# Gate projection of a delta layer: pairs of weight items, 512 moving columns, one PSUM bank per token tile

### What does this kernel compute?

```python
def gated_deltanet(u, w_in, conv_w, a_log, dt_bias, norm_gain, w_out):
    proj = u @ w_in
    qkv = jax.nn.silu(causal_dwconv(proj[..., :GDN_QKV_DIM], conv_w))
    z = proj[..., GDN_QKV_DIM:GDN_QKV_DIM + GDN_VAL_DIM].reshape(B, S, GDN_V_HEADS, GDN_HEAD_V)
    ...
    o = chunk_gated_delta_rule(q, k, v, g, beta)
    o = rms_norm_2(o, norm_gain) * jax.nn.silu(z)
    return o.reshape(B, S, GDN_VAL_DIM) @ w_out
```

### What does the change do?

An item now holds 512 columns of `z` for four of the eight input tiles, so that two items, an even one and the odd one behind it, make up 512 columns. A product moves 512 weight columns instead of 256, and there are 192 instead of 384; an item is 24 products: 12 for t = 0, then 12 for t = 1. Bank 3 now holds token tile 0 and bank 7 token tile 1, through both items of a pair. The sum for t = 0 is complete at half of the odd item (`z_rows`), that for t = 1 at its end. Gate i with even i now reads bank 3 after half of item i + 1; gate i with odd i reads bank 7 after item i. PE may start t = 0 of the next pair after the even gate and t = 1 after the odd gate. ACT's order is now split of item 3, gate 0, gate 1, split of item 4, split of item 5, gate 2, the decay exponentials, gate 3, split of item 6, split of item 7, gate 4, gate 5. The products of an item wait for `w_hi` first and for `w_lo` at the third product. The stretches of products keep their share of the work: 3, 69, 99, and in `solve_first` 6, 5, 3, 3, 2, 1, 1 (21 in all). The host packs the columns accordingly; the number and size of the items stay.

```diff
@@ -1091,26 +1091,32 @@
-            z_chunks = [0]
+            z_products = [0]
 
             def z_part(n):
 
-                for c in range(z_chunks[0], z_chunks[0] + n):
-                    i, t, kk = c // 16, c % 16 // 8, c % 8
-                    if c % 16 == 0:
-                        pe.wait_ge(w_lo_done, FIRST["gdn_z"] + i + 1)
-                        if i < 2:
-
-                            pe.wait_ge(a_decays, i + 1)
+                for c in range(z_products[0], z_products[0] + n):
+                    i, t, kk, part = c // 24, c % 24 // 12, 4 * (c // 24 % 2) + c % 12 // 3, c % 3
+                    if c % 24 == 0:
+                        high_ready(FIRST["gdn_z"] + i)
+                    if c % 24 == 2:
+                        low_ready(FIRST["gdn_z"] + i)
+                    if i % 2 == 0 and kk == 0 and part == 0:
+                        if i == 0:
+
+                            pe.wait_ge(a_decays, t + 1)
                         else:
 
-                            pe.wait_ge(z_used, i - 1)
-                    last = exact(bank[3 + 4 * (i % 2)][:, 256 * t:256 * t + 256],
-                                 weights(FIRST["gdn_z"] + i, 256 * kk, 256 * kk + 256),
-                                 left(kk, 128 * t, 128 * t + 128), kk == 0, kk == 7, True)
-                    if c % 16 == 15:
+                            pe.wait_ge(z_used, i - 1 + t)
+                    w, a = weights(FIRST["gdn_z"] + i, 512 * (kk % 4), 512 * (kk % 4) + 512), left(kk, 128 * t, 128 * t + 128)
+                    a, w = ((a[0], w[0]), (a[1], w[0]), (a[0], w[1]))[part]
+                    last = nc.tensor.matmul(bank[3 + 4 * t][:, :], a, w, start=kk == 0 and part == 0,
+                                            stop=kk == 7 and part == 2)
+                    if c % 24 == 23:
                         last.then_inc(item_done, 1)
-                z_chunks[0] += n
+                    elif c % 48 == 35:
+                        last.then_inc(z_rows, 1)
+                z_products[0] += n
@@ -1218,10 +1224,10 @@
-                z_part(2)
+                z_part(3)
                 rows(15)
                 turn_sums()
-                z_part(46)
+                z_part(69)
@@ -1383,16 +1389,16 @@
                 prod_32(0, 0)
                 prod_32(0, 1)
-                z_part(4)
+                z_part(6)
                 inv_32(0, 0)
                 inv_32(0, 1)
+                z_part(5)
+                prod_64(0, 0)
                 z_part(3)
-                prod_64(0, 0)
+                prod_64(0, 1)
+                z_part(3)
+                inv_T_32(0, 0)
                 z_part(2)
-                prod_64(0, 1)
-                z_part(2)
-                inv_T_32(0, 0)
-                z_part(1)
                 inv_T_32(0, 1)
                 z_part(1)
                 inv_T_64(0, 0)
@@ -1457,7 +1463,7 @@
-            z_part(66)
+            z_part(99)
             solve_first()
@@ -1899,8 +1905,13 @@
             def z_gate(i):
-                act.wait_ge(item_done, FIRST["gdn_z"] + i + 1)
-                nc.scalar.activation(z_silu[:, i, :], bank[3 + 4 * (i % 2)][:, :], ACT.Silu).then_inc(z_used, 1)
+                t = i % 2
+                if t == 0:
+                    act.wait_ge(z_rows, i // 2 + 1)
+                else:
+                    act.wait_ge(item_done, FIRST["gdn_z"] + i + 1)
+                nc.scalar.activation(z_silu[:, i - t:i - t + 2, 256 * t:256 * t + 256],
+                                     bank[3 + 4 * t][:, :].rearrange("p (n c) -> p n c", n=2), ACT.Silu).then_inc(z_used, 1)
@@ -2024,8 +2035,11 @@
             for i in range(5):
-                z_gate(i)
+                if i % 2:
+                    z_gate(i)
                 split(FIRST["gdn_z"] + 3 + i)
+                if i % 2 == 0:
+                    z_gate(i)
                 if i == 2:
                     decays_out(0, 0)
                     decays_out(0, 1)
@@ -3204,7 +3218,7 @@
-    items += _column_items(gdn[:, :6144]) + _wide_items(a["gdn_w_out_2"][0])
+    items += _column_items(gdn[:, :4096]) + _wide_items(gdn[:, 4096:6144]) + _wide_items(a["gdn_w_out_2"][0])
```

More of the change, by code:

```diff
@@ L341, in two_blocks @@
         r_out, r_out_read = sem("r_out"), sem("r_out_read")
-        z_used, rest_copied = sem("z_used"), sem("rest_copied")
+        z_used, z_rows, rest_copied = sem("z_used"), sem("z_rows"), sem("rest_copied")
         o_last = sem("o_last")
```

### What did one profiled run look like?

How to read it: one execution, slowest core, us unless ns; L and a number is a source line. 1 busy time by engine, 2 the same in 40 slices (tenths; PEclk the granted TensorE clock), 3 DMA queues, 4 the chain that set the end, 5 groups by cost and what they waited for, 6 DMA issues and landing times.

```text
span 1322.1 us, 21965 instructions
## 1 busy us (share of the span) xinstructions
PE 1294.6 (98%) x8296; PEld 1146.4 (87%) x8296; DVE 980.7 (74%) x1629; ACT 727.2 (55%) x1173; POOL 100.7 (8%) x95
## 2 busy tenths in 40 slices
PE   8999999999999999999999999999999999999998
PEld 6888889998888888987888888899998888888887
DVE  6877777767687777787676667799897965766666
ACT  5444446666554443775655555677553544655553
POOL 1000000000000000120000000013102820000000
PEclk9999999999999999999999999999999999999999
DMA  8655545720356555414355555455431133555552
GB/s 304 213 204 189 189 168 176 255 96 1 131 203 210 189 190 188 148 61 145 111 198 190 190 189 191 156 171 176 164 107 55 66 100 134 181 191 190 190 191 96
DMA packets 30601, 214.80 MB, mean 162 GB/s; under 512 B 3649, under 2 KB 3777, under 8 KB 5185
## 3 DMA queue, kind: packets, MB, share of 16 engines
q1 hardware_dynamic: 30096, 212.23, 45.8%
q0 software_dynamic: 432, 1.57, 0.4%
HBM read 212.74 MB, written 1.05 MB: 162 GB/s over the span
## 4 chain that ended last, share of the span: by engine, by line
PE 86%; DVE 7%; ACT 3%; issue 2%; DMA 1%; POOL 0%; SPq 0%; POOLq 0%; DVEq 0%; ACTq 0%
PE bank L508 24%; PE bank L669 23%; PE bank L503 19%; PE bank L705 5%; PE bank L496 5%; PE bank L884 1%; ACT w_hi L1486 1%; DVE w_lo L2212 1%; DVE w_lo L2220 1%; PE bank L934 1%; PE bank L903 1%; PE bank L561 1%; PE bank L1125 1%; DVE aT L2446 1%; DMA raw<-weights 1%
## 5 line engine op out<-in xcount | busy, mean ns | idle before, releaser
L2212 DVE TENSOR_TENSOR w_lo<-raw,w_hi 128x2048 fp32r<-128x2048 f32 x150 | 346.4, 2311 | 114.6 <-ACT w_hi L1486 114.2
L1486 ACT ACTIVATE w_hi<-raw 128x2048 fp32r<-128x2048 f32 x198 | 377.7, 1909 | 70.0 <-PE bank L705 34.9
L669 PE MATMUL bank<-aT,w_hi 128*128 128x512 f32 x1424 | 340.6, 391 | 0.6 <-DVE aT L2239 0.5
L669 PEld LDWEIGHTS bank<-aT,w_hi 128*128 128x128 f32 x1424 | 263.6, 188 | 54.5 <-DVE aT L2239 1.4
L508 PEld LDWEIGHTS bank<-aT,w_lo 128*128 128x128 f32 x1664 | 212.4, 191 | 7.0
L508 PE MATMUL bank<-aT,w_lo 128*128 128x256 f32 x1664 | 215.9, 283 | 0.0
L503 PE MATMUL bank<-w_hi,hT_hi 128*128 128x512 f32 x400 | 157.2, 393 | 0.0
L508 PE MATMUL bank<-w_lo,hT_hi 128*128 128x512 f32 x400 | 152.9, 392 | 3.8 <-DVE w_lo L2220 3.8
L705 PE MATMUL bank<-w_hi,hT_lo 128*128 128x512 f32 x322 | 125.8, 391 | 0.0
L503 PE MATMUL bank<-w_hi,aT 128*128 128x256 f32 (+1 forms) x736 | 119.0, 313 | 0.4 <-DVE aT L2239 0.2
L2220 DVE TENSOR_TENSOR w_lo<-raw,w_hi 128x1024 fp32r<-128x1024 f32 x97 | 117.9, 1218 | 0.0
(11 more groups left out here) (394 smaller groups left out, 1731.3 us busy)
## 6 DMA issues: line engine op xcount, KB each, us to landing
raw<-weights SPq DMA_DIRECT2D x198, 1024.0 KB, 4.9
post_gain<-post_gains POOLq DMA_DIRECT2D x3, 512.0 KB, 4.4
residual<-x SPq DMA_DIRECT2D x2, 512.0 KB, 4.1
raw<-weights SPq DMA_DIRECT2D x2, 512.0 KB, 7.1
out<-residual SPq DMA_DIRECT2D x2, 512.0 KB, 2.6
par<-params SPq DMA_DIRECT2D x1, 809.0 KB, 11.3
con<-consts SPq DMA_DIRECT2D x1, 520.0 KB, 10.9
con<-consts SPq DMA_DIRECT2D x1, 64.0 KB, 4.2
```

Of the source, the lines that this page charges most:

```text
L669: nc.tensor.matmul(to[part][:, :], w, aT[:, k, :, :].rearrange("p a c -> p (a c)"), start=k == 0, stop=False)
L1486: nc.scalar.activation(w_hi[:, i % 3, :], raw[:, i % 3, :], ACT.Copy).then_inc(w_hi_done, 1)
L2212: nc.vector.tensor_tensor(w_lo[:, i % 3, :], raw[:, i % 3, :], w_hi[:, i % 3, :].bitcast(f32), ALU.subtract).then_inc(w_lo_done, 1)
```

### How long did it take before?

| | us |
|---|---|
| median of three runs | 1323.09 |
| lowest and highest run | 1321.48, 1325.58 |
| profiled execution, its own time | 1323.89 |
| profiled execution, span from first to last instruction | 1322.1 |
| TensorE busy in the span | 1294.6 |
| VectorE busy in the span | 980.7 |
| ScalarE busy in the span | 727.2 |

### What did the forecast say?

PE and DVE were taken to run nearly abreast, DVE last by 0.17 us at the first block step. Late DVE +0.7, block-step fill -0.3, clock +1.2 make +1.6: 1323.09 becomes 1324.7 us, range 1321.2 to 1326.6.

### What happened to the run time?

The kernel needs nearly the same time, 0.14% more.

The changed kernel takes 1326.03 us (median), the kernel before 1324.14 us in the runs made beside it: a ratio of 1.0014 with a 95% interval of 1.0008 to 1.0021, so 1.9 us more (1.1 to 2.8). That is inside the 0.3% called no change, on the slow side of zero, and the forecast was +1.6 us. The profiled execution took 1326.24 us for a span of 1324.4. One of the 20 executions of the changed kernel took 2587.12 us, for a reason that isn't known, and the ratio leaves it out.

What follows compares the result with a forecast made beforehand.

Steps and rivals of the forecast that it cites:

- The spacing: PE's gate products: 512-column products follow each other every 0.226 us, against 0.120 for 256, so PE gains 2.6 us.
- Rival (5): Gate products: 512 columns cost twice 256, 0.240 us, PE gains nothing and gate 2 comes later; +1.7 us, chance 0.02.
- The tie: At the first block step, `prod_32(0, 0)`: DVE's transpose came last, only 0.17 us after PE could have begun.
- Rival (4): Ahead of the block steps: PE decides all along and its matmul gain counts in full; -2.6 us, chance 0.08.
- DVE's waits: Ahead of DVE's weight splits near 972 and 977: waits of 0.69 and 0.62 us vanish, DVE 1.3 us ahead.
- The seventh split: On ACT behind gate 2, exponentials, table loads and gate 3: comes late, leaving DVE and `prod_32(0, 0)` 0.7 us later.
- Rival (3): ACT gets to the seventh split in time, so DVE keeps its 1.3 us lead; -1.6 us, chance 0.13.
- PE's waits: PE stands from 984.9 to 985.6 for gate 3's bank, then 2.3 us ahead of `prod_32(0, 0)`.
- The block steps: Gate products filling between block steps go from 42 at 0.120 to 21 at 0.226 us: -0.3 us in sum.
- The clock: Behind PE's wait at the first block step the clock falls to 0.50, costing 1.2 us, between 0 and 1.7.
- Rival (2): At the first block step: DVE comes last but the clock stays at 1.00; +0.4 us, chance 0.27.
- rival (6): From 1002 through the block steps the clock stays low, until the output projection; +4.6 us or above, chance 0.06.

Runs made afterwards that it cites:

- e3: Changed kernel with each product of 512 columns issued as two of 256, same order, banks and gates; 1325.34 us, ratio 1.0012 to the kernel before.
- e6: Kernel before, with ACT's split of the next weights put ahead of every gate; 1323.74 us, ratio 0.9996.
- e7: Kernel before, with 21 of the 48 products of the sixth gate item left out; 1325.08 us, ratio 1.0011.
- e1: Changed kernel, with the decay exponentials ahead of gate 2 on ACT instead of behind it; 1322.28 us, ratio 0.9985 to the kernel before.
- e4: Changed kernel, with token tile 1 of the third pair summed in spare bank 6 instead of bank 7; 1326.16 us, ratio 1.0026 to the kernel before.
- e2: Changed kernel, with eight unread 512-column products put into PE's wait ahead of the first block step; 1323.38 us, ratio 1.0000 to the kernel before.
- e5: Kernel of e1, with four gate products moved from among the block steps to ahead of the first; 1320.03 us, ratio 0.9967 to the kernel before.
- e8: Changed kernel, with 9 of the 24 products of its sixth gate item left out; 1328.97 us, ratio 1.0042 to the kernel before.

### Why was the prediction right, and where its terms were off?

**The spacing** was forecast at 0.226 us and is 0.227. Rival (5), that 512 columns save PE nothing, falls with that. Only the spacing could tell: rival (5) priced the time at +1.7 us, 0.1 from the forecast, and e3, which is its case, came out at +1.6.

**The tie** of DVE and PE at `prod_32(0, 0)` is shown by e6 (DVE 0.39 us sooner, the block step 0.17 us and no more) and by e7 (2.5 us less PE work, 0.15 us sooner). Rival (4), PE's gain in full, falls with it.

**DVE's waits** went as forecast, and the fourth to sixth splits followed on the elimination steps, with 0.21 us left of the first wait: DVE began its sixth split 1.12 us sooner, counted from the first gate product, for a forecast of 1.3.

**The seventh split.** Rival (3), that ACT gets to it in time, falls. The steps on ACT, as forecast and as measured: gate 2 to 980.2 and 980.6, exponentials to 983.7 and 984.1, gate 3 from 985.0 and 985.4, the split from 985.5 and 985.9, DVE from 987.5 and 987.91. Of the 0.4 us, 0.23 are the later start of the stage (957.23 for 957.00). Against the stage's start DVE begins 30.68 - 29.78 = 0.90 us later than before; by `prod_32` this is 0.74, for a forecast of 0.7. Two readings on the way are off by rounding: 973.8 + 2.8 is 976.6 and not 976.7, and 985.6 + 0.1 is 985.7 and not 985.75; neither moves the sum. e1 shows that the queue behind gate 2 is the cause.

**PE's waits** were forecast at 0.7 us (984.9 to 985.6) for gate 3 and 2.3 ahead of `prod_32`; they are 0.64 and 2.04. e4 shows that the first doesn't delay the block step: without it `prod_32` stays at 45.43.

**The block steps** are the term that was mis-sized. I gave their fill -0.3 us. The clock hides that in the changed kernel, but e1 and e2, at full clock, show it: 13.78 and 13.76 us against 13.84. In e1's timeline the seven fills, each from its first gate product to the next small product, take 1.60, 1.35, 0.90, 0.89, 0.66, 0.43 and 0.34 us, in sum 6.17; before, they took 1.62, 1.27, 0.90, 0.91, 0.54, 0.55 and 0.46, in sum 6.25. I had counted spacings only. What is left beside them is (6.25 - 42 x 0.120) / 7 = 0.17 us for each fill before and (6.17 - 21 x 0.227) / 7 = 0.20 after: beside its spacings a fill costs 0.03 us more with the longer products, seven times, which is the missing 0.2 us. Why it does isn't shown.

**The clock** was given 1.2 us, between 0 and 1.7. e2 makes it 1.43. Rival (2), a clock that stays, falls with the 0.50 from 1004 on, and rival (6) with the full clock from 1008 on. The chain shows where the loss lies: from 1003.37 to 1008.36 six gate products, 32 products of 32x32 and five gate products took 2.27, 0.99 and 1.73 us; at full clock, in e1's chain, they took 1.60, 0.62 and 1.35. So the eleven gate products lost 1.05 us, a little less than the 6 x 0.2 that I had counted, and the small products 0.37, which I had called too little to add. The other executions point the same way: the mean granted clock was 0.9964 over the 19 executions of the changed kernel, 0.9972 to 0.9974 in each of the three sets of executions of the kernel before that ran beside the experiments, and 0.9982 over the 12 of e2.

Together: +0.74 - 0.08 + 1.43 = +2.09, for a forecast of +0.7 - 0.3 + 1.2 = +1.6. The forecast was right in its mechanism at each step that the runs tested; its errors of 0.2 us in two terms pointed the same way. The time alone would have told little, since the range of 1321.2 to 1326.6 us took in four of the six cases. And the 1326.03 us lie near its top for one reason more: the forecast counted from 1323.09, the median of three runs, and that of twenty is 1324.14. How the measured 1.9 us divide between the clock and the late DVE in the mean over executions isn't measured: the division rests on one profiled execution of each kernel.

### What carries over to other kernels?

Before counting a gain in matmul time, find the instruction at which the engines meet and see which of them comes last there, and by how much: here the tie was 0.17 us, so the 2.3 us that PE gained ahead of it were worth nothing until DVE was freed too. When an order on ScalarE is changed, look for table loads that land behind a wait; putting the exponentials where ACT stood idle (e1) took 3.8 us off the changed kernel. Whether that order would gain as much at 256 columns was not tried. And time taken off TensorE that becomes a wait can cost more than it saved: behind the 2.04 us here the clock fell, for 1.43 us. Spend the wait on work from the other side of it (e5).

### What did the runs show of the hardware?

Which waits brought the clock down. Ahead of the first block step PE stood 0.25 (e5), 0.38 (e2), 1.05 (e1) and 1.28 us (e3), and the clock behind was 1.00; it stood 2.04 (after), 2.39 (e7), 2.87 (e4) and 2.87 us (e8), and the clock fell to 0.50 in part or all of the next microseconds. With the three waits of the earlier trace rows, six of the seven of 1.7 us and more were followed by 0.50, and none of the four shorter ones here. Two of the six had a shorter wait beside them: 0.87 us behind the one of 1.72, and 0.93 ahead of e8's. The Trainium skill ("TensorE: Matmul & The Clock Gate", section "HAM oscillation — how this bites in real kernels") has it that waits between bursts of matmuls throttle the array; these runs agree, at 2.04 us and above in each of four cases, though the waits in the page's own example are longer than these.

How long the low level lasts isn't given by the wait. Behind 2.04 us in the changed kernel it was a good 3 us, behind 2.87 in e4's profile also a few (0.73 and 0.70 in the two windows from 1003 to 1009, 1.00 from 1009), and behind 2.87 in e8's some 27 us, across the same block steps, with PE reported busy in nearly all of it. e8 alone had the wait of 0.93 us shortly before; whether that decides was not tried.

At 0.50 a product of 512 columns takes 0.43 us (e8, 1004.87 to 1005.30), at 1.00 0.227. The Trainium skill's section "Back-to-back issue gap" on the same page gives N/1.2 and N/2.4 + 2.5 ns for an isolated matmul of N columns, by estimate 0.427 and 0.216 us here: at the low level the trace agrees, at the high one it shows 0.011 us more.

The scatter of the times goes with the clock. Of 35 executions of the kernel before, those with a mean granted clock of 1.000 took 1321.44 us in the mean (3), of 0.999 1322.33 (7), of 0.997 1323.91 (17) and of 0.996 1325.39 us (8). Falls of the clock that come in some executions and not in others would explain that, but one execution of each kernel was traced, so it isn't shown. A change like this one is partly a change in how often the clock is low: 23 of the 77 executions before, over all three sets beside the experiments, were at 0.996 or lower, and 11 of 19 after.
